# Last layer of a three-layer network: GpSimd's crossed sums of x begun after five of eight blocks, and their parts split in other units

## What was changed

GpSimd now waits, before its first crossed sum, until five of the eight up units of the second half (`u0b`) are done. The four blocks of t2 and t3 are split at steps 7, 9, 11 and 13 in place of 3, 5, 7 and 9. The four blocks of t1 are split two at a time at steps 14 and 15, the last two down units, in place of one at each of the steps 10 to 13. Amounts of work, operands and tiles are the same.

```diff
@@ def cross_pool(self, pool) @@
             t2_f, t3_f = half(r_t, 0), half(s_t[:, 0, :], 0)
+            pool.wait_ge(mm_done, u0b.base + 7)
@@ def cross_act(self, act, step) @@
-            if step in (3, 5, 7, 9):
-                b = (step - 3) // 2
+            if step in (7, 9, 11, 13):
+                b = (step - 7) // 2
                 if b == 0:
                     act.wait_ge(mm_done, u0b.base + 2)
                 act.wait_ge(*self.t_sub.at(8 * b + 8))
                 act.activation(self.factors[2][0][:, b, :], half(r_t, 0), ACT.Copy).then_inc(self.t_hi.s, 1)
                 act.activation(self.factors[4][0][:, b, :], half(s_t[:, 0, :], 0), ACT.Copy).then_inc(self.t_hi.s, 1)
-            if 10 <= step < 10 + HB:
-                b = step - 10
+            for b in ((0, 1) if step == 14 else (2, 3) if step == 15 else ()):
                 act.wait_ge(mm_done, v0b.base + 2)
                 act.activation(xh[:, b, HALF:S], t_f[:, b, :], ACT.Copy).then_inc(self.t_hi.s, 1)
```

## The computation

```python
def _layer(x, ...):
    ...
    x = _ln_affine(ALPHA * x + (1 + g1) * mix, ln1_g, ln1_b)
    h2 = _ln_plain(x) * (1 + sc2) + sh2
    ff = jnp.square(jax.nn.relu(h2 @ w_ff1 + b_ff1)) @ w_ff2 + b_ff2
    return _ln_affine(ALPHA * x + (1 + g2) * ff, ln2_g, ln2_b)
```

## Baseline

| | before |
|---|---|
| median of 3 runs | 3494.57 us (3493.64 to 3496.64) |
| the profiled execution | 3492.18 us, span 3490.1 us |
| TensorE matmul busy | 3396.1 us, 97% |
| VectorE busy | 2275.3 us, 65% |
| ScalarE busy | 1460.6 us, 42% |
| GpSimd busy | 907.7 us, 26% |

### One profiled run, no edit

One profiled execution on the slowest core, in us unless ns is written; L12 is line 12 of the kernel. 1 busy time (PEld: TensorE's weight loads), 2 busy tenths in 40 slices (PEclk: granted clock), 3 DMA queues, 4 the chain that ended last, 5 costly groups with the idle time before them and its releaser, 6 DMA issues. The chain is left out here.

```text
span 3490.1 us, 41665 instructions
## 1 busy us (share of the span) xinstructions
PE 3396.1 (97%) x15550; PEld 2734.1 (78%) x15550; DVE 2275.3 (65%) x2997; ACT 1460.6 (42%) x2336; POOL 907.7 (26%) x562
## 2 busy tenths in 40 slices
PE   9999999999999999999999999999999899999998
PEld 7767888888877777767888888878886777888876
DVE  7996567666566566667666665564567777665666
ACT  4345432323444444455433322455454443333343
POOL 0006432212261000013331120354123557111115
PEclk9999999999999999999999999999999999999998
DMA  2102222232132111112322223332331222111113
GB/s 103 42 31 80 93 82 85 85 97 67 58 102 71 32 48 41 42 55 79 103 91 85 92 90 112 93 91 91 99 98 47 73 85 84 49 55 54 50 54 103
DMA packets 96921, 260.90 MB, mean 75 GB/s; under 512 B 10481, under 2 KB 33393, under 8 KB 96753
## 3 DMA queue, kind: packets, MB, share of 16 engines
q1 hardware_dynamic: 96752, 258.64, 23.5%
HBM read 243.40 MB, written 6.82 MB: 72 GB/s over the span
## 5 line engine op out<-in xcount | busy, mean ns | idle before, releaser
L206 PE MATMUL ps<-xh,whi 128*128 128x512 f32 x1368 | 525.9, 398 | 14.9 <-POOL xl L486 8.1
L189 DVE TENSOR_TENSOR wlo<-stage,whi 128x1024 fp32r<-128x1024 f32 (+1 forms) x240 | 379.7, 1582 | 227.7 <-ACT whi L182 226.6
L206 PE MATMUL ps<-xh,wlo 128*128 128x512 f32 x1368 | 518.0, 392 | 0.0
L206 PE MATMUL ps<-xl,whi 128*128 128x512 f32 x1368 | 517.6, 392 | 0.0
L182 ACT ACTIVATE whi<-stage 128x1024 fp32r<-128x1024 f32 (+1 forms) x240 | 250.7, 1044 | 522.5 <-PE ps L206 453.0
L206 PEld LDWEIGHTS ps<-xh,whi 128*128 128x128 f32 x1368 | 258.8, 189 | 79.3 <-DVE wlo L189 9.7
L206 PEld LDWEIGHTS ps<-xh,wlo 128*128 128x128 f32 x1368 | 258.8, 189 | 55.2
L206 PEld LDWEIGHTS ps<-xl,whi 128*128 128x128 f32 x1368 | 259.2, 189 | 52.7
L1725 PE MATMUL ps<-xh,whi 128*128 128x512 f32 x672 | 261.4, 389 | 0.0
L1725 PE MATMUL ps<-xl,whi 128*128 128x512 f32 x672 | 261.4, 389 | 0.0
L1725 PE MATMUL ps<-xh,wlo 128*128 128x512 f32 x672 | 261.4, 389 | 0.0
(11 more groups left out here) (593 smaller groups left out, 7779.8 us busy)
## 6 DMA issues: line engine op xcount, KB each, us to landing
stage<-in_w_ff SPq DMA_DIRECT2D x74, 512.0 KB, 3.5
stage<-in_w_gate SPq DMA_DIRECT2D x58, 512.0 KB, 3.4
stage<-in_w_up SPq DMA_DIRECT2D x58, 512.0 KB, 3.4
stage<-in_w_in SPq DMA_DIRECT2D x50, 512.0 KB, 3.4
ada<-in_w_ada SPq DMA_DIRECT2D x48, 512.0 KB, 4.4
stage<-in_w_qkv SPq DMA_DIRECT2D x43, 512.0 KB, 3.4
stage<-in_w_out SPq DMA_DIRECT2D x24, 512.0 KB, 3.4
stage<-in_w_down SPq DMA_DIRECT2D x24, 512.0 KB, 3.7
```

Source lines behind the costliest of these rows:

```text
L189: dve.tensor_tensor(wlo[slot][:, n], stage[slot][:, n], whi[slot][:, n].bitcast(F32), ALU.subtract).then_inc(w_split, 1)
L206: done = pe.matmul(acc[:, h * HALF:(h + 1) * HALF], wt[slot][:, w], xt[:, b, h * HALF:(h + 1) * HALF], start=b == 0 and wt is whi and xt i ...
```

## Measured

Change in run time: +0.33%.

The changed kernel takes 3504.24 us (median of 7 runs, 3501.46 to 3509.66) against 3494.57 us (7 runs, 3486.61 to 3496.95); the ratio of the runs is 1.0033 with a 95% interval of 1.0023 to 1.0042, that is 8 to 15 us slower. Its page begins as follows (busy time, share of the span, instructions).

A forecast was written before the change was run, and what follows sets the result against it. TensorE was taken to set the pace around the change. The terms +10 (wait), +2 (clock) and -2.5 (hand-over) sum to +9.5 us, giving 3504 us, range 3496 to 3510.

The forecast's parts named there:

- The wait, +10 us: At the fast pair, TensorE waits about 10 us for weight sums queued behind t4, which waits for the late t1 split.
- The clock, +2 us: At that TensorE wait before the fast pair's next matmuls, the idle engine's slower granted clock may cost 2 us more.
- The hand-over, -2.5 us: Where the second half's up units meet its down units, GpSimd's later start returns 2 to 3 us of 7.6.
- Units one to five: Second half's up units: GpSimd's first sums move some 33 us later, so these units run undisturbed.

## Looking back

### Why the prediction was right

**The main cause.** The change splits t1 only in the last two down units. GpSimd can't begin t4 before that, has all four blocks of t4 ahead of the first pair's weight sums in its queue, and TensorE reaches the pair's third product 11.7 us before that weight sum is split. With the late t1 splits alone in the kernel before, everything else left as it was, TensorE waited 9.3 us at the same place, the stretch was 9.4 us longer and the kernel took 1.0037 (1.0027 to 1.0047) of its time. The prediction had said this, with a wait of 10 us.

**The forecast of 3504 us** was right in its direction and in its main term: measured were 3504.24 us, 1.0033 times the time before, which is 8 to 15 us more, and the forecast's sum is +9.5 us. That the time was met to a quarter of a microsecond is luck: the seven executions of each kernel spread over 8 us and more, and of the three terms of the sum one was too small and one failed. In one profile of each kernel, the stretch from the normalisation's last low part on GpSimd to the first sum of the second fast pair is 13.25 us longer after the change. Its terms:

- *The wait, +10 us:* 11.9 us, of which 11.7 are idle time. The forecast counted from the moment when VectorE puts out the result of down unit five: t4 begins 3.5 us later, the split weight sum is ready 26 us later, and TensorE asks for it 16.2 us later. With the late t1 splits alone in the kernel before these are 3.0, 25.5 and 16.1 us. In the changed kernel the chain is as long (2.6 and 24.9 us), but TensorE asks 13.1 us after that output, because the output itself is late: VectorE stands until 2951.53 for the split of GpSimd's last t2 and t3, which end at 2950.31, and only behind it makes unit five's output and the last weight block's split. The forecast left this out.
- *The clock, +2 us:* 2.9 us. From the start of the third product to the next pair's first sum the kernel before takes 41.4 us, the changed one 44.3. In the 10 us in which the long wait ended the granted clock was 0.54, near the lower of the two levels (1.2 GHz of 2.4), and twelve matmuls took 5.3 us where they take 2.7. In the kernel with the t1 splits late alone, and in the changed kernel without the wait at GpSimd's start, the same term is 1.5 and 1.8 us.
- *The hand-over, -2.5 us:* this step failed. GpSimd's later start was to return 2 to 3 us of the waits where the up units hand over to the down units. There it did: the waits of the last up units and the first two down units fell from 5.9 to 2.8 us. But the later t2 and t3 splits now stand in the down units, where ScalarE and VectorE wait for GpSimd's late sums (5.7 and 3.6 us ahead of the sixth unit's weight split) before they go on to the weights. TensorE waits 0.9 us ahead of the fourth and 2.1 us ahead of the sixth down unit, where it was full before. In all the units wait about 5.9 us before and 5.9 us after. The profile shows 1.5 us returned, but that is the clock alone: before, it was at 0.83 for 10 us after these waits, and after it stayed at 1.00. Two other kernels with the changed order up to there (the two with weight sums moved ahead of most of t4), and the same waits, show a dip to 0.83 and return nothing; the kernel with the t1 splits late alone has the waits of before and no dip. So the 1.5 us belong to the execution, not to the change.

**What the late start cost.** Units one to five, which it leaves undisturbed, had nothing to return: before, TensorE was busy in all of the 27 us from 2869 to 2896. A start after five of eight units puts GpSimd's first block of sums on units six to eight, beside VectorE's busiest stretch. Without that wait GpSimd makes the first block early, then stands still for 30.5 us until the first t2, t3 split, and the units' waits fall to 2.6 us, 2.0 of them ahead of the sixth down unit; the wait at the pair stays 11.7 us. Taken in turn, the parts of the change cost, by the length of the stretch: t1 splits late +9.4 us, t2 and t3 splits later -1.7 us, start wait +5.5 us. Those are differences of single profiles, with up to 1.6 us of the clock's dip in each, and 1.1 us of the last is the clock behind the long wait; the whole kernels' times order the steps less surely, since their intervals are about 7 us wide or more.

**Where the late t4 strikes.** It is not the weight sums' place alone. With three of them moved ahead of t4's last blocks the third product ran at once, and TensorE lost 10.0 us at the fifth instead, for a copy that ScalarE had queued behind its t4 splits; the kernel was as slow as the changed one. With those splits moved back too, 4.4 us were left at the seventh product, the only one that reads t4, and the ratio to before was 1.0017 (1.0008 to 1.0027). With the t1 splits brought forward to one step after their block's t2 and t3, t4 followed GpSimd's other sums without a pause and the pair still waited 5.0 us, since the late start had moved the whole row of sums; and the units waited 7.6 us in place of 5.9.

What stays open: no kernel was run with the late start alone, since by the order of the code its old t2, t3 splits would hold ScalarE before the fifth unit, so what the start and the later t2, t3 splits each add to the units' waits is not told apart; and why the clock dips behind the same waits in one execution and not in another is not shown.

### What to carry to other kernels

When work is delayed to take it off a crowded stretch, follow its whole queue to the first consumer of whatever stands last in it: here that was not a crossed sum at all but the weight sum behind it, which had ended 6.4 us ahead of its product and now came about 15 us later. Where several engines work through fixed queues, moving one item ahead shifts the wait to the next queue that has the late item in front; here two queues had to be reordered together before time came back. And pick the quiet stretch by who is beside the work: a start at the fifth of eight units put it on the worst ones.

### What the runs showed of the hardware

Several of VectorE's instructions on SBUF took two to three times as long beside GpSimd. Two weight splits of the changed kernel, the first with GpSimd idle, the second beside it:

```profile
2890.48 1.22 DVE L189 TENSOR_TENSOR wlo<-stage,whi 128x1024 fp32r<-128x1024 f32 x1
...
2896.76 2.32 DVE L189 TENSOR_TENSOR wlo<-stage,whi 128x1024 fp32r<-128x1024 f32 x1
```

And in the same kernel one operand from SBUF, ahead of t4 and beside it, and an instruction with one operand from PSUM, beside it:

```profile
2952.74 0.48 DVE L3472 TENSOR_SCALAR x<-x,gb 128x512 f32<-128x512 f32 x1
...
2956.26 1.51 DVE L3472 TENSOR_SCALAR x<-x,gb 128x512 f32<-128x512 f32 x1
2957.81 0.75 DVE L3475 SCALAR_TENSOR_TENSOR x<-ps,mod,x 128x512 f32<-128x512 f32 x1
```

The split goes from 1.22 to 2.32 us and the scaling of x from 0.48 to 1.51, while the output from PSUM takes 0.75 us with or without GpSimd (without it at 2953.26). GpSimd's own sums stretch from 1.26 to 2.27 us. The Trainium skill's page "SBUF — State Buffer", section "Who interferes with whom", says that a VectorE instruction with two SBUF inputs contends with a GpSimd instruction that reads SBUF, and that tensor_scalar can enter a mode that takes the ports shared with GpSimd, while one with at most one SBUF input outside such a mode does not contend; the rows agree in all three.

Behind the same waits of about 5.9 us, and after the same instructions up to there, the granted clock fell to about 0.83 for 10 us in some profiles and stayed at 1.00 in others: it fell in the kernel before and not in the one with the t1 splits late alone, and it fell in the two kernels with weight sums moved ahead of most of t4 and not in the changed one. The difference is about 1.5 us and comes from the execution, not from the kernel.
